# First attention of a two-layer transformer: latent turned by token tile, rotary queries turned inside the query products

## The edit

In the projection's second tile, the transposes of latent tile 0 now come before the last two of its eight chunks, and `q_rope(0)` waits for each token tile's halves by itself. On ScalarE the latent's tile 0 is copied out before the casts of the query weights, and the cast of the fourth query unit follows the copy of latent tile 1. `turn_queries(0)` moves between the two heads of `q_nope(0, 1)`; the plain queries are copied out in two parts, and the scores of two heads at a time wait for their part. The exponential's table is loaded early by a dummy activation. `q_nope(1, 1)` moves from the loop's turn 3 to turn 4 and its copy behind the fifth exponential; the first three output row units move to turns 5 to 7, and the fourth is cut in two over turns 8 and 9. The casts of the first two output units come one head earlier on both engines.

```diff
--- before.py
+++ after.py
@@ -305,7 +305,7 @@
 
         YR_BANK, YF_BANK = (2, 4), (0, 6)
 
-        ROPE_BANK, NOPE_BANK = (6, 2), ((4, 5), (1, 3))
+        ROPE_BANK, NOPE_BANK = (6, 2), ((4, 3), (1, 3))
 
         block = ctx.enter_context(nc.Block())
 
@@ -900,29 +900,32 @@
                 squares(qlat[:, t, :], f"q{t}", t, None)
 
             dq_done = latest(DQ[-1])
+            tile0()
+            q_out(0)
             uq_high(0)
             uq_high(1)
-            tile0()
-            q_out(0)
             q_squares(0)
             uq_high(2)
-            uq_high(3)
+            flip_high(0, 6)
             act.wait_ge(*dq_done)
             q_out(1)
-            flip_high(0, 6)
+            uq_high(3)
             flip_high(1, 7)
             q_squares(1)
             uq_high(4)
             uq_high(5)
-            def queries_out(half):
-
-                act.wait_ge(slot_used[UQ[4 * half + 3]], q_uses[half])
-                for b in range(2):
-                    nc.scalar.copy(qnt[:, 4 * half + 2 * b:4 * half + 2 * b + 2, :].rearrange("p c n -> p (c n)"),
-                                   ps[:, NOPE_BANK[half][b], :]).then_inc(sem("qnt_ready"), 1)
+            def queries_out(half, b):
+
+                if b == 0:
+                    act.wait_ge(sem("qnope_full"), half + 1)
+                else:
+                    act.wait_ge(slot_used[UQ[4 * half + 3]], q_uses[half])
+                nc.scalar.copy(qnt[:, 4 * half + 2 * b:4 * half + 2 * b + 2, :].rearrange("p c n -> p (c n)"),
+                               ps[:, NOPE_BANK[half][b], :]).then_inc(sem("qnt_ready"), 1)
 
             q_uses = [use[UQ[3]], use[UQ[7]] + 1]
-            queries_out(0)
+            queries_out(0, 0)
+            nc.scalar.activation(st("table"), half_neg[:, 0:1], ACT.Exp)
 
             def queries_turned(r):
 
@@ -931,10 +934,11 @@
                                ).then_inc(sem("qrt_ready"), 1)
 
             queries_turned(0)
+            queries_out(0, 1)
             uq_high(6)
             uq_high(7)
 
-            def exponentials(kind, scale, probs, turned_probs, sums_of, after=None):
+            def exponentials(kind, scale, probs, turned_probs, sums_of, after=None, between=None):
 
                 for i in range(H + 1):
                     if i < H:
@@ -944,6 +948,8 @@
                             ins = nc.scalar.activation(blk, blk, ACT.Exp, bias=st(f"{kind}_nmax{i}", TT)[:, t:t + 1],
                                                        scale=scale, accum_out=sums_of(i, t))
                         ins.then_inc(sem(kind + "_exp_done"), 1)
+                        if between:
+                            between(i)
                     if i >= 1:
                         act.wait_ge(sem(kind + "_pt_full"), i)
                         nc.scalar.copy(turned_probs[:, (i - 1) % 2, :], ps[:, 6, 0:3 * P]
@@ -959,16 +965,21 @@
 
             def between_heads(i):
                 if i == 1:
-                    queries_out(1)
+                    queries_out(1, 0)
                     queries_turned(1)
-                if i in (2, 3, 4):
-                    highs(WO[2 * i - 4:2 * i - 2])
+                    highs(WO[0:2])
                 if i in (2, 4, 6):
                     outputs_high(i - 2)
+                if i in (3, 4):
+                    highs(WO[2 * i - 4:2 * i - 2])
                 if i == H - 1:
                     highs(WO[6:8])
 
-            exponentials("mla", MLA_SCALE, p_sb, pt_sb, lambda i, t: st(f"mla_sum{i % 2}", TT)[:, t:t + 1], between_heads)
+            def last_queries(i):
+                if i == 4:
+                    queries_out(1, 1)
+
+            exponentials("mla", MLA_SCALE, p_sb, pt_sb, lambda i, t: st(f"mla_sum{i % 2}", TT)[:, t:t + 1], between_heads, last_queries)
             outputs_high(H - 2)
             done = latest(WO[-1])
             after_rows("post_mix1", "pre_ffn11", done, following("ffn11"))
@@ -1524,8 +1535,8 @@
             uq_low(1)
             count("tile0_done")
             uq_low(2)
+            flip_low(0, 6)
             uq_low(3)
-            flip_low(0, 6)
             flip_low(1, 7)
             uq_low(4)
             uq_low(5)
@@ -1581,9 +1592,11 @@
             def between_heads(i):
                 if i == 0:
                     rotate_queries(1)
+                if i == 1:
+                    lows(WO[0:2])
                 if i in (2, 4, 6):
                     flip_low_pair(i - 2, 7)
-                if i in (2, 3, 4):
+                if i in (3, 4):
                     lows(WO[2 * i - 4:2 * i - 2])
                 if i == H - 1:
                     lows(WO[6:8])
@@ -1881,7 +1894,7 @@
                             ins = product(ps[:, bank + t, :], kt(k, t), rhs, k == 0, k == KC - 1)
                     ins.then_inc(slot_used[s], 1)
 
-            def opening(k, n_of, width=BANK):
+            def opening(k, n_of, width=BANK, between=None):
 
 
                 base = seen["kt_ready"] - 2
@@ -1894,6 +1907,8 @@
                         if t == 0 and s == 3:
 
                             flip_h(k, 1)
+                        if t and s == 3 and between:
+                            between()
                         for c in range(2):
                             kc = 2 * s + c
                             rhs = slot(s, lambda x: x[:, c * BANK:c * BANK + width])
@@ -2181,35 +2196,43 @@
             pe.wait_ge(sem("knt_ready"), 4)
             pe.wait_ge(sem("v_read"), 2)
             ffn_rest(4)
-            opening(4, lambda s: use[s])
+            def flip_latent(t):
+                pe.wait_ge(sem("qlat_ready"), t + 1)
+                flip(t, lambda c, t: qlat[:, t, c * P:(c + 1) * P], (6 + t,))
+
+            opening(4, lambda s: use[s], between=lambda: flip_latent(0))
             for s in range(4):
                 take(s)
-            for t in range(TT):
-                pe.wait_ge(sem("qlat_ready"), t + 1)
-                flip(t, lambda c, t: qlat[:, t, c * P:(c + 1) * P], (6 + t,))
-            pe.wait_ge(sem("kt_ready"), seen["kt_ready"])
+            flip_latent(1)
+            latent_kt = seen["kt_ready"] - 2
             def q_rope(half):
 
                 units = UQ[4 * half:4 * half + 4]
                 for s in units:
                     made(s, take(s))
                 for t in range(TT):
+                    if half == 0:
+                        pe.wait_ge(sem("kt_ready"), latent_kt + t + 1)
                     for c, s in enumerate(units):
                         ins = product(ps[:, ROPE_BANK[half], t * 4 * ROPE:(t + 1) * 4 * ROPE], kt(c, t),
                                       slot(s, lambda x: x[:, 0:4 * QW].rearrange("p (h n) -> p h n", h=4)[:, :, P:QW]),
                                       c == 0, c == 3)
                 ins.then_inc(sem("qrope_full"), 1)
 
-            def q_nope(half, b):
+            def q_nope(half, b, between=None):
 
                 units = UQ[4 * half:4 * half + 4]
                 for e in range(2):
                     at_ = (2 * b + e) * QW
+                    if e and between:
+                        between()
                     for c, s in enumerate(units):
                         ins = product(ps[:, NOPE_BANK[half][b], e * S:(e + 1) * S], slot(s, lambda x: x[:, at_:at_ + P]), kt(c),
                                       c == 0, c == 3)
                         if b and e:
                             ins.then_inc(slot_used[s], 1)
+                if b == 0:
+                    ins.then_inc(sem("qnope_full"), 1)
 
             def turn_queries(half):
                 pe.wait_ge(sem("qrope_ready"), half + 1)
@@ -2223,8 +2246,7 @@
 
             q_rope(0)
             q_nope(0, 0)
-            q_nope(0, 1)
-            turn_queries(0)
+            q_nope(0, 1, lambda: turn_queries(0))
 
             def attention(kind, scores, output, probs, probs_ready, turned_probs, filler):
 
@@ -2251,8 +2273,9 @@
 
             def mla_scores(i):
                 bank, e = ps[:, 4 + i % 2, :], ROPE * (i % 2)
+                if i % 2 == 0:
+                    pe.wait_ge(sem("qnt_ready"), i // 2 + 1)
                 if i == 4:
-                    pe.wait_ge(sem("qnt_ready"), 4)
                     pe.wait_ge(sem("qrt_ready"), 2)
                 for t in range(TT):
                     dst = bank[:, 0:P] if t == 0 else bank[:, P:3 * P]
@@ -2273,7 +2296,6 @@
                 if i % 2:
                     ins.then_inc(sem("flip_full"), 1)
 
-            pe.wait_ge(sem("qnt_ready"), 2)
             pe.wait_ge(sem("qrt_ready"), 1)
             kt_mla = seen["kt_ready"]
 
@@ -2281,13 +2303,23 @@
 
                 if i == 1:
                     q_rope(1)
-                if 2 <= i < 4:
-                    q_nope(1, i - 2)
+                if i == 2:
+                    q_nope(1, 0)
                 if i == 3:
                     turn_queries(1)
-                if 6 <= i < 10:
-                    pe.wait_ge(sem("kt_ready"), kt_mla + (i - 6) // 2 + 1)
```

(14 more changed lines are left out.)

## What the kernel has to compute

```python
...
def rms_norm(x, g):
    x32 = x.astype(jnp.float32)
    y = x32 * lax.rsqrt(jnp.mean(x32 * x32, axis=-1, keepdims=True) + RMS_EPS) * g.astype(jnp.float32)
    return y.astype(x.dtype)

def apply_rope(x, cos, sin):
    cos = cos.astype(x.dtype)
    sin = sin.astype(x.dtype)
    x1, x2 = jnp.split(x, 2, axis=-1)
    return jnp.concatenate([x1 * cos - x2 * sin, x2 * cos + x1 * sin], axis=-1)

def mla_mixer(n, k_nope, k_rope, v, w_dq, q_norm_g, w_uq, w_o, cos, sin):
    b, s, _ = n.shape
    q = (rms_norm(n @ w_dq, q_norm_g) @ w_uq).reshape(b, s, N_HEADS, QK_NOPE + QK_ROPE)
    q_nope = q[..., :QK_NOPE]
    q_rope = apply_rope(q[..., QK_NOPE:], cos[:, :, None, :], sin[:, :, None, :])
    scale = (QK_NOPE + QK_ROPE) ** -0.5
    outs = []
    for blk in range(s // Q_BLOCK):
        q0, q1 = blk * Q_BLOCK, (blk + 1) * Q_BLOCK
        sc = (jnp.einsum('bqhd,bkhd->bhqk', q_nope[:, q0:q1], k_nope[:, :q1])
              + jnp.einsum('bqhr,bkr->bhqk', q_rope[:, q0:q1], k_rope[:, :q1]))
        sc = sc.astype(jnp.float32) * scale
        q_idx = q0 + jnp.arange(Q_BLOCK)
        k_idx = jnp.arange(q1)
        sc = jnp.where(k_idx[None, :] <= q_idx[:, None], sc, NEG_INF)
        p = jax.nn.softmax(sc, axis=-1).astype(v.dtype)
        outs.append(jnp.einsum('bhqk,bkhd->bqhd', p, v[:, :q1]))
    o = jnp.concatenate(outs, axis=1).reshape(b, s, N_HEADS * V_DIM)
    return o @ w_o
...
```

## The kernel as it stood

| | |
|---|---|
| median of 3 runs | 1442.67 us (1441.01 to 1445.43) |
| profiled execution | 1443.44 us, span 1441.7 us |
| TensorE matmuls (PE) | 1399.6 us busy, 97% of the span |
| VectorE (DVE) | 871.5 us, 60% |
| ScalarE (ACT) | 774.5 us, 54% |
| mean granted clock of TensorE | 0.989 |
| chain that ended last | PE 93%, DVE 4%, ACT 2%, issue 1% |
| latent projection to last output row products | about 765 to 849 us in the span |

### Its profile

The page is one execution under the profiler, slowest core; times in us unless marked ns, Lnnn a source line. Parts: engine busy times, 40 slices in busy tenths (PEclk is TensorE's granted clock), DMA queues, the critical chain, the costliest instruction groups (busy, mean ns, idle before and its releaser), DMA issues.

```text
span 1441.7 us, 19377 instructions
## 1 busy us (share of the span) xinstructions
PE 1399.6 (97%) x6460; PEld 1147.4 (80%) x6460; DVE 871.5 (60%) x1332; ACT 774.5 (54%) x1250; POOL 62.6 (4%) x80
## 2 busy tenths in 40 slices
PE   7999999989999998999998999999999999999999
PEld 5888878767888887888887678888877778888887
DVE  6655555856755556655555666555566655675554
ACT  6555556534655545555555456555566555565552
POOL 0000010500000001000001000000001000000000
PEclk9999999999999999999999899999999999999999
DMA  8766626555666654666552156656545552566661
GB/s 269 231 204 211 212 78 226 170 175 161 205 197 201 187 167 130 204 202 191 188 172 78 59 175 198 205 181 193 156 139 156 166 169 93 176 220 191 193 190 50
DMA packets 197344, 251.14 MB, mean 174 GB/s; under 512 B 17734, under 2 KB 136100, under 8 KB 197292
## 3 DMA queue, kind: packets, MB, share of 16 engines
q1 hardware_dynamic: 197168, 250.45, 55.3%
q10 hardware_dynamic: 124, 0.03, 0.0%
HBM read 249.37 MB, written 1.05 MB: 174 GB/s over the span
## 4 chain that ended last, share of the span: by engine, by line
PE 93%; DVE 4%; ACT 2%; issue 1%; DMA 0%; SPq 0%; ACTq 0%; DVEq 0%
PE ps L1827 29%; PE ps L1829 28%; PE ps L1828 28%; DVE wlo L1166 2%; PE ps L1853 2%; PE ps L1951 2%; PE ps L2419 1%; PE ps L2421 1%; ACT whi L588 1%; PE ps L2261 1%; PE ps L2102 0%; PE ps L2260 0%; DVE h L1278 0%; DVE fg L1270 0%; DVE ktlo L1288 0%
## 5 line engine op out<-in xcount | busy, mean ns | idle before, releaser
L1166 DVE SCALAR_TENSOR_TENSOR wlo<-raw,gcol,whi 128x512 fp32r<-128x512 f32 (+1 forms) x600 | 437.0, 775 | 280.2 <-ACT whi L588 278.8
L1827 PE MATMUL ps<-whi,kthi 128*128 128x512 f32 (+2 forms) x1384 | 553.3, 400 | 21.8 <-DVE wlo L1166 12.1
L1829 PE MATMUL ps<-whi,ktlo 128*128 128x512 f32 (+2 forms) x1384 | 542.2, 392 | 0.0
L1828 PE MATMUL ps<-wlo,kthi 128*128 128x512 f32 (+2 forms) x1384 | 541.6, 391 | 0.0
L588 ACT ACTIVATE whi<-raw,gcol 128x512 fp32r<-128x512 f32 (+1 forms) x600 | 398.0, 714 | 241.1 <-PE ps L1829 230.7
L1827 PEld LDWEIGHTS ps<-whi,kthi 128*128 128x128 f32 x1384 | 264.0, 191 | 79.7 <-DVE wlo L1166 11.0
L1829 PEld LDWEIGHTS ps<-whi,ktlo 128*128 128x128 f32 x1384 | 263.8, 191 | 55.2
L1828 PEld LDWEIGHTS ps<-wlo,kthi 128*128 128x128 f32 x1384 | 264.5, 191 | 50.3
L1174 DVE TENSOR_TENSOR wlo<-raw,whi 128x1024 fp32r<-128x1024 f32 x140 | 170.0, 1224 | 112.3 <-ACT whi L592 112.0
L592 ACT CAST whi<-raw 128x1024 fp32r<-128x1024 f32 x140 | 145.5, 1051 | 143.9 <-PE ps L1829 137.1
L1827 PE MATMUL ps<-whi,hthi 128*128 128x512 f32 x400 | 156.1, 390 | 0.0
(11 more groups left out here) (227 smaller groups left out, 846.2 us busy)
## 6 DMA issues: line engine op xcount, KB each, us to landing
raw<-in_ffn_w_gate SPq DMA_DIRECT2D x176, 256.0 KB, 2.9
raw<-in_ffn_w_up SPq DMA_DIRECT2D x176, 256.0 KB, 3.1
raw<-in_ffn_w_down SPq DMA_DIRECT2D x160, 256.0 KB, 3.3
raw<-in_w_in SPq DMA_DIRECT2D x80, 256.0 KB, 3.4
raw<-in_gmlp_w_in SPq DMA_DIRECT2D x64, 256.0 KB, 3.1
raw<-in_w_gate SPq DMA_DIRECT2D x44, 256.0 KB, 2.9
raw<-in_w_up SPq DMA_DIRECT2D x44, 256.0 KB, 3.1
raw<-in_w_down SPq DMA_DIRECT2D x40, 256.0 KB, 3.3
```

Source lines behind the costliest of these rows:

```text
L1166: ins = nc.vector.scalar_tensor_tensor(out=wlo[:, s, cut], in0=raw[:, s, cut], scalar=gcol[:, k:k + 1], in1=f32(whi[:, s, cut]), op0=ALU.m ...
L1827: nc.tensor.matmul(dst, lhs[0], rhs[0], start=first, stop=False)
L1828: nc.tensor.matmul(dst, lhs[0], rhs[1], start=False, stop=False)
L1829: return nc.tensor.matmul(dst, lhs[1], rhs[0], start=False, stop=last)
```

## Expected

TensorE was taken to bound the kernel (93% of the chain of waits). The terms 1.3 + 3.7 + 1.5 + 1.5 - 0.2 = 7.8 us, less about 1 us, led to 1436 us, range 1432 to 1440.5 us.

## Timing with the edit

The kernel needs nearly the same time, 0.4% less.

| | before | after |
|---|---|---|
| first comparison, medians of 5 runs | 1445.27 us | 1437.64 us (1435.0 to 1440.31) |
| ratio, 95% interval | | 0.996 (0.9942 to 0.9978) |
| profiled execution, span | 1441.7 us | 1438.6 us |
| TensorE matmuls, busy | 1399.6 us, 97% | 1399.3 us, 97% |
| mean granted clock | 0.989 | 0.989 |

What follows compares the result with a forecast made beforehand.

Steps and rivals of the forecast that it cites:

- 1.31 us before the first scores: First attention: TensorE's wait for the copy of the turned queries should go, giving 1.3 us.
- 2.6 us of waits (1.3 + 1.5 - 0.2): First attention: 1.3 us before the first scores, 1.5 us at a turn of probabilities, rotary products up to 0.2 us later.
- 5.2 us of clock (3.7 + 1.5): First attention: full clock gives back 3.7 us behind the first scores' wait and about 1.5 us behind the 1.54 us wait.
- about 1 us: Expected loss from the sum, to new small waits and to runs whose clock fell less than in the profiled one.
- The wait of 1.54 us at a turn of probabilities: First attention: output rows one turn earlier fill this wait; the half clock behind it, some 3 us, returns about 1.5 us.
- The 3.7 us for the clock behind the first scores: 10 us near clock 0.50 held 10 x 12 / 19 = 6.3 us of work, so 3.7 us come back.
- the wait before the rotary columns: First attention: this 1.40 us wait should stay; the rotary products start where they did, or 0.2 us later.
- The prediction's list of new waits: New small waits, part of the about 1 us loss; it named the second rotation, needed two fillers sooner.
- The way to the other side: Waits for fourth query unit and second rotation grow to over a microsecond each, the clock falls after both: 1447 us.

## Afterwards

### Why the prediction was right, and where a step of it missed

The prediction was 1436 us with a range of 1432 to 1440.5 us; the changed kernel took 1437.64 us and, measured again, 1437.57 us. Against the medians of the kernel before in the same two comparisons, 1445.27 and 1441.2 us, the gain is 7.6 and 3.6 us; 6.7 us were forecast. Below, the attention is the stage from the latent projection's first product to the first squares of the attention's output, and the first and third scores are those of the first and the third head.

**The main cause.** TensorE stood idle for 1.31 us before the first scores, and its clock was half behind that wait. With the rotary queries turned inside the query products and the first copy released alone, the wait is gone and the clock stays full: first to third scores took 7.04 us after, against 11.45 and 10.12 us in two executions before. With this part of the change alone the kernel took 1436.57 us against 1442.29 us (ratio 0.9944 to 0.9987). That the idle time is what drops the clock there was shown apart: with eleven unneeded matmuls in that gap and nothing else changed, the first scores started no earlier, yet first to third scores took 7.12 us. Over all eight profiled executions (the kernel before and the changed kernel twice each, three kernels with one part of the change, one with the gap filled), the four that had a wait there (1.31 us three times, 0.77 us once) have half clock behind it, and the four that had none do not. Of the 9.2 us by which the whole attention became shorter in the first two profiles, 2.9 us were waits and the other 6.3 us are put down to the clock; against another execution of the kernel before it was 6.1 us, of which 2.9 us were waits.

**The sizes.** The forecast summed 2.6 us of waits (1.3 + 1.5 - 0.2) and 5.2 us of clock (3.7 + 1.5), less about 1 us. The mechanism was right, but that the total came so near is partly luck. The wait of 1.54 us at a turn of probabilities gave back 1.15 us, not 1.5; two waits that the sum did not have, 0.65 and 0.73 us, fell to 0.30 us and nothing, and made up for it. Of the 6.3 us of clock some 1.4 us are a fall that the forecast did not read: in the first execution the clock was half behind the wait of 1.40 us before the rotary columns (0.61 and 0.53 in the two stretches from 780 to 784 us), and the first scores came 27.04 us after the projection's start; in the second execution it stayed full there and they came after 25.60 us. The 3.7 us for the clock behind the first scores came from counting 12 matmuls in a stretch against 19; 3.1 and 4.4 us were measured. The count takes in matmuls that only reach into a stretch, and the starts give the rate better:

```profile
786.00 0.28 PE L1828 MATMUL ps<-ktlo,whi 128*128 128x256 f32 x1
786.12 0.28 PE L1829 MATMUL ps<-kthi,wlo 128*128 128x256 f32 x1
...
800.07 0.41 PE L1827 MATMUL ps<-whi,kthi 128*128 128x256 f32 x1
800.28 0.41 PE L1828 MATMUL ps<-wlo,kthi 128*128 128x256 f32 x1
```

They lie 0.12 us apart at full clock and 0.21 us at half, so 10 us at half clock held about 5.7 us of work, and 4.3 us would come back by this estimate.

**The latent.** The prediction said that the wait before the rotary columns would stay, because all four query units are needed and the fourth is cast behind the copy of latent tile 1. It stayed: 1.42 us, for that cast. Only the size was off: the rotary products start 0.5 us later, not 0.2, because the turns inside the projection push its end back and TensorE then waits 0.78 us instead of 0.34 us for the copy of tile 1. With the latent's tile 0 turned early and nothing else changed, the ratio was 1.0005 (0.9982 to 1.0028): this part gains nothing that could be measured.

**The output rows.** The wait of 1.54 us fell to 0.39 us and the clock behind it held, as forecast. Missed was the last wait: with the rows one turn earlier, TensorE stands 1.96 us before the last output rows instead of 1.74 us, for a low half of the last heads' outputs that VectorE writes behind those of the last two weight units, and the clock then fell to 0.54 and 0.61 in the two stretches from 838 to 842 us: by an estimate 2 x (0.46 + 0.39) = 1.7 us lost. The prediction's list of new waits did not have it. So in the traces the parts do not add up. With the rows and the last queries in their other turns alone the ratio was 0.9973 (0.9952 to 0.9994), and the attention took 45.30 us from the third scores on, where the whole change took 46.92 us with this clock fall in it. With only the rotary queries turned earlier and the first copy released alone it took 46.92 us as well: a 1.55 us wait was still there, but no clock fall behind it.

**The step that failed** is the one that took the profiled execution as typical up to "about 1 us". The same program's attention took 87.68 and 84.62 us, its second mixer (a later stage of the same network) 202.87 and 208.63 us, by where the clock fell. The second mixer took back 6.2 us of the gain in the first pair of profiles. The diff does not touch it, and the kernel before can have the slower one too; but in all six executions whose attention ended at 849.30 us or earlier the second mixer took 208.6 to 209.1 us, and in the two that ended at 851.12 and 853.10 us it took 200.9 and 202.9 us. Whether an earlier end brings the slower mixer, or chance does, is not shown. The Trainium skill, "TensorE: Matmul & The Clock Gate", Part 1, "What's actually happening", says that the number of slow matmuls at a kernel's start differs from run to run of one kernel, and that the clock knows two ratios, half and full. These traces agree on the two: cut finer, the clock after the change is 0.50 from 838.2 to 841.4 us and 1.00 from 841.6 us on, where the stretches of 2 us show 0.54 and 0.61. The difference from run to run lies in the middle of the kernel here.

**The way to the other side** was that the waits for the fourth query unit and for the second rotation each grow to over a microsecond and pull the clock down. The first did cost 1.42 us, in place of a wait as long, and no clock fall followed it in the changed kernel; the turn of the second rotation has no wait, and the fifth head's scores wait 0.30 us for its copy, where they waited 0.65 us before.

**What stays open**: why the clock stayed full behind some waits and fell behind others of the same length, and what brings the slower second mixer and how often. Behind a wait of 1.54 us at the turn of probabilities it fell; with only the rotary queries turned earlier and the first copy released alone it stayed full behind 1.55 us there. Behind 1.96 us before the last output rows it fell in both executions of the changed kernel; with the rows and last queries moved alone it stayed full behind 1.95 us.

### What to carry to other kernels

Price a wait of TensorE with the clock behind it: here 1.3 us of idle time before the first scores cost 3 to 4 us more in slow products, though not every wait of such a length was followed by half clock, so look at the granted clock in the stretch after each gap before ranking gaps by length. Two repairs of one stage need not add up, since a gap that one leaves or lengthens can take back part of what the other gave, as the last wait of 1.96 us and the half clock behind it did here. Cut the span at marks that both traces share before believing a difference of spans: a stage that the diff does not touch moved by 6 us between executions of one program.

### What was unexpected of the hardware

With the output rows and the last queries alone in other turns, a wait of 0.77 us before the first scores was followed by half clock for as long as one of 1.31 us in an execution of the kernel before: first to third scores, those of the first and the third head, took 10.11 and 10.12 us. The second mixer had its slower time in six of eight profiled executions, and in those its times lie within 0.5 us of each other. Runs of one program spread widely: the kernel before from 1435.99 to 1446.99 us in 31 runs, the changed kernel from 1428.0 to 1440.3 us in ten. In the first five runs of the changed kernel the highest mean clock, 0.994, belongs to the shortest span, 1433.2 us, and the lowest, 0.989, to the longest, 1438.6 us.
